# Vectors by channel: which queue loads them, and when, in a two-block transformer kernel

## What was changed

In `norm_turn` and `recurrence` ScalarE issues the loads of the vectors by channel, at the start of its own block, and SyncE begins with the rows. The broadcast row of `norm_turn` gets a semaphore of its own, and VectorE computes the gains after the first tile's normalisation instead of ahead of it. `nw` and `dd` of the output projection move to tiles that live through the whole mamba layer; a new block, `load_vectors`, has ScalarE issue their loads between the time-step phase and the input projection.

```diff
@@ norm_turn
             @block.sync
             def _(sp):
-                with nc.allow_non_contiguous_dma(reason="vectors by channel"):
-                    for i, s in enumerate(sets):
-                        for j, r in enumerate(s):
-                            if r is not None:
-                                sp.dma_start(cols[:, i, j], col_view(r, KD)).then_inc(c_in, 16)
                 if first:
-                    sp.dma_start(wrow[:, :], row_bcast(first[0])).then_inc(c_in, 16)
+                    sp.dma_start(wrow[:, :], row_bcast(first[0])).then_inc(w_in, 16)
...
+                with nc.allow_non_contiguous_dma(reason="vectors by channel"):
+                    for i, s in enumerate(sets):
+                        for j, r in enumerate(s):
+                            if r is not None:
+                                act.dma_start(cols[:, i, j], col_view(r, KD)).then_inc(c_in, 16)
                 for i in range(n):
                     act.wait_ge(x_in[i % 2], 16 * (i // 2 + 1))
...
-                v.wait_ge(c_in, 16 * (ncol + (1 if first else 0)))
-                for i, s in enumerate(sets):
...
+                def gains():
+                    v.wait_ge(c_in, 16 * ncol)
+                    for i, s in enumerate(sets):
...
                     v.tensor_scalar(xn[:, i % 2], x2[:, i % 2], rs[:, j:j + 1], None, ALU.mult).then_inc(xn_done, 1)
+                    if i == 0:
+                        gains()
@@ out_project_c
-                with nc.allow_non_contiguous_dma(reason="vectors by channel"):
-                    sp.dma_start(nw[:, :], col_view(A["m_norm_w"][0], kt)).then_inc(c_in, 16)
-                    for e in range(2):
-                        sp.dma_start(dd[e * 64:(e + 1) * 64, :], A["m_d"][0].rearrange("(a k e) -> e a k", a=1, e=2)[e].to_broadcast([64, kt])).then_inc(c_in, 16)
                 load_q(0)
...
-                act.wait_ge(c_in, 48)
+                act.wait_ge(vec_in, 48)
...
-                v.wait_ge(c_in, 48)
+                v.wait_ge(vec_in, 48)
@@ new
+def load_vectors(nc, A, nw, dd, vec_in):
+
+    with nc.Block() as block:
+        @block.scalar
+        def _(act):
+            with nc.allow_non_contiguous_dma(reason="vectors by channel"):
+                act.dma_start(nw[:, :], col_view(A["m_norm_w"][0], DI // P)).then_inc(vec_in, 16)
+                for e in range(2):
+                    act.dma_start(dd[e * 64:(e + 1) * 64, :], A["m_d"][0].rearrange("(a k e) -> e a k", a=1, e=2)[e].to_broadcast([64, DI // P])).then_inc(vec_in, 16)
@@ mamba_layer
                     mamba_steps(nc, C, A, S, hT, dt[:, :, :], la[:, :, :], tend, edec, cw)
+            load_vectors(nc, A, nw, dd, vec_in)
             mamba_inputs(nc, C, A, S, h1, h2, cw)
@@ recurrence
             @block.sync
             def _(sp):
-                with nc.allow_non_contiguous_dma(reason="logits by channel"):
-                    for l in range(2):
-                        for d in range(2):
-                            sp.dma_start(lg[:, l, d], col_view(A["hg_lb_logits_2"][l, d], HH)).then_inc(c_in, 16)
...
             @block.scalar
             def _(act):
                 ch = Chain(act, a_step)
+                with nc.allow_non_contiguous_dma(reason="logits by channel"):
+                    for l in range(2):
+                        for d in range(2):
+                            act.dma_start(lg[:, l, d], col_view(A["hg_lb_logits_2"][l, d], HH)).then_inc(c_in, 16)
```

More of the change, by code:

```diff
@@ L274, in norm_turn @@
         pt = f.ps("pt", [P, 2, KD, P])
-        c_in, x_in, v_chain, ss_done = f.sem("c_in"), f.sem2("x_in"), f.sem("v_chain"), f.sem("ss_done")
+        c_in, w_in, x_in, v_chain, ss_done = f.sem("c_in"), f.sem("w_in"), f.sem2("x_in"), f.sem("v_chain"), f.sem("ss_done")
         rs_done, p_chain, xn_done, turned = f.sem("rs_done"), f.sem("p_chain"), f.sem("xn_done"), f.sem("turned")
@@ L362, in _ @@
                 ch = Chain(v, v_chain)
-                v.wait_ge(c_in, 16 * (ncol + (1 if first else 0)))
-                for i, s in enumerate(sets):
[L365 to L369, removed]
+                def gains():
+                    v.wait_ge(c_in, 16 * ncol)
+                    for i, s in enumerate(sets):
+                        if s[1] is None:
+                            e = v.tensor_copy(gain[:, i], cols[:, i, 0])
+                        else:
+                            e = v.scalar_tensor_tensor(out=gain[:, i], in0=cols[:, i, 1], scalar=1.0, in1=cols[:, i, 0], op0=ALU.add, op1=ALU.mult)
+                        ch.done(e)
                 def evict(i):
@@ L388, in _ @@
                         v.wait_ge(rs_done, j + 1)
+                        if i == 0:
+                            v.wait_ge(w_in, 16)
                         if i >= 2:
@@ L540, in _, with out_project_c @@
                     g.wait_ge(stored[s], 16 * len(range(s, len(steps), NS)))
-def out_project_c(nc, name, C, A, S, w, tiles, dst):
+def out_project_c(nc, name, C, A, S, w, tiles, dst, nw, dd, vec_in):
     K = w.shape[0]
@@ L565, in out_project_c @@
         ms, rs = f.sb("ms", [P, n]), f.sb("rs", [P, n])
-        nw, dd = f.sb("nw", [P, kt]), f.sb("dd", [P, kt])
         acc = f.ps("acc", [P, 2, 2, HALF])
         ss = f.ps("ss", [P, n])
-        sems = ("c_in", "gates_in", "rounded", "w_split", "a_done", "a1_done", "a2_done", "q_mm", "sq_done", "t_done", "ss_mm", "v_chain", "y_done", "ms_done", "rs_done")
-        c_in, gates_in, rounded, w_split, a_done, a1_done, a2_done, q_mm, sq_done, t_done, ss_mm, v_chain, y_done, ms_done, rs_done = (f.sem(x) for x in sems)
+        sems = ("gates_in", "rounded", "w_split", "a_done", "a1_done", "a2_done", "q_mm", "sq_done", "t_done", "ss_mm", "v_chain", "y_done", "ms_done", "rs_done")
+        gates_in, rounded, w_split, a_done, a1_done, a2_done, q_mm, sq_done, t_done, ss_mm, v_chain, y_done, ms_done, rs_done = (f.sem(x) for x in sems)
         w_in, r_in, stored, q_in = f.sem2("w_in", RW), f.sem2("r_in"), f.sem2("stored"), f.sem2("q_in", RA)
@@ L2171, in _, with mamba_layer @@
                     p.wait_ge(stored[b], 16 * (NI // 2))
-def mamba_layer(nc, C, A, S, make_hT):
+def load_vectors(nc, A, nw, dd, vec_in):
[6 more added lines that the diff above has]
+                    act.dma_start(dd[e * 64:(e + 1) * 64, :], A["m_d"][0].rearrange("(a k e) -> e a k", a=1, e=2)[e].to_broadcast([64, DI // P])).then_inc(vec_in, 16)
+def mamba_layer(nc, C, A, S, make_hT, nw, dd, vec_in):
     with ExitStack() as c2:
@@ L3153, in normed @@
                   [(A["norm_w"][0], m(1, 0, 1), m(1, 0, 0)), (A["norm_w"][0], m(0, 0, 1), m(0, 0, 0))], hT, mod=(A, S))
-    mamba_layer(nc, C, A, S, normed)
-    out_project_c(nc, "m_out", C, A, S, A["m_out_w"][0], [(rows[i], m(1 if i < CT else 0, 0, 2)) for i in range(TT)], S["h1"])
+    with Phase(nc, "mv") as f:
+        nw, dd, vec_in = f.sb("nw", [P, DI // P]), f.sb("dd", [P, DI // P]), f.sem("vec_in")
+        mamba_layer(nc, C, A, S, normed, nw, dd, vec_in)
+        out_project_c(nc, "m_out", C, A, S, A["m_out_w"][0], [(rows[i], m(1 if i < CT else 0, 0, 2)) for i in range(TT)], S["h1"], nw, dd, vec_in)
 def second_layer(nc, C, A, S):
```

## What the kernel has to compute

```python
def rmsnorm(x, w):
    y = xf * lax.rsqrt(jnp.mean(xf * xf, axis=-1, keepdims=True) + EPS)
    return (y * w).astype(x.dtype)

in_lat = rmsnorm(h_lat, norm_w[i]) * (1.0 + scl[:, None]) + sh[:, None]      # before each mixer
in_ctx = rmsnorm(h_ctx, norm_w[i]) * (1.0 + sclc) + shc

# mamba mixer, d_skip is m_d (32 heads), norm_w is m_norm_w (2048)
def finish(y, xs, z):
    y = (y + dsk * xs).reshape(b_, L, M_DI)
    return rmsnorm(y * jax.nn.silu(z), norm_w) @ out_w

lb_table = jnp.cumsum(jax.nn.softmax(hg_lb_logits, axis=0), axis=0)          # gated recurrence
```

## Where the time went without the edit

| | us |
|---|---|
| median of 3 runs | 5493.89 |
| lowest, highest | 5488.27, 5495.88 |
| profiled execution, its own time | 5491.84 |
| its span | 5490.0 |
| PE busy | 4272.3 (78%) |
| DVE busy | 2497.6 (45%) |
| ACT busy | 1643.0 (30%) |
| POOL busy | 839.3 (15%) |

### Profiler output for the unedited kernel

How to read it: one execution, slowest core, us unless ns; L and a number is a source line. 1 busy time by engine, 2 the same in 40 slices (tenths; PEclk the granted TensorE clock), 3 DMA queues, 4 the chain that set the end, 5 groups by cost and what they waited for, 6 DMA issues and landing times. The chain is left out here.

```text
span 5490.0 us, 67412 instructions
## 1 busy us (share of the span) xinstructions
PE 4272.3 (78%) x26282; PEld 3317.4 (60%) x26282; DVE 2497.6 (45%) x4216; ACT 1643.0 (30%) x3032; POOL 839.3 (15%) x1046
## 2 busy tenths in 40 slices
PE   3799996996978899996668487537977786399994
PEld 1688885774763778885566477514554355366662
DVE  2355555996650376664421277545542241322222
ACT  3122222664120245553221355224422121011110
POOL 2000000110000120000100255322001100222321
PEclk7799997998989899998879788769997997599997
DMA  6222221223641000003422100110042125188895
GB/s 233 56 92 82 87 89 68 94 93 117 180 133 65 30 16 9 9 9 103 147 73 93 66 16 20 36 32 5 9 122 94 54 93 197 34 350 353 338 355 224
DMA packets 387082, 586.92 MB, mean 107 GB/s; under 512 B 102792, under 2 KB 278408, under 8 KB 361040
## 3 DMA queue, kind: packets, MB, share of 16 engines
q1 hardware_dynamic: 323472, 466.45, 25.1%
q0 software_dynamic: 56384, 116.11, 5.9%
q10 hardware_dynamic: 6912, 0.05, 0.1%
HBM read 586.70 MB, written 129.97 MB: 131 GB/s over the span
## 5 line engine op out<-in xcount | busy, mean ns | idle before, releaser
L1759 PE MATMUL mp_acc<-h0T,mp_w 128*128 128x512 f32 (+1 forms) x3456 | 664.0, 356 | 12.5 <-DVE mp_w L1815 12.5
L1759 PEld LDWEIGHTS mp_acc<-h0T,mp_w 128*128 128x128 f32 x3456 | 573.3, 190 | 103.3 <-DVE mp_w L1815 12.9
L1280 DVE TENSOR_REDUCE a_at_mx<-a_at_S 128x1 f32<-128x1280 f32 x128 | 191.0, 1492 | 193.2 <-PE a_at_S L1225 193.2
L414 PE MATMUL n_pt<-constants,n_xn 128*128 128x128 f32 x368 | 82.7, 402 | 196.4 <-DVE n_xn L397 196.3
L637 PE MATMUL m_out_acc<-m_out_w,m_out_a 128*128 128x512 f32 x864 | 204.3, 396 | 19.5 <-DVE m_out_a L699 19.5
L1822 DVE SCALAR_TENSOR_TENSOR mp_ca<-mp_u,m_cw,mp_ca 128x1284 f32<-128x1284 f32 x128 | 199.2, 1556 | 4.5
L414 PEld LDWEIGHTS n_pt<-constants,n_xn 128*128 128x128 f32 x368 | 67.2, 210 | 218.3 <-DVE n_xn L397 216.6
L1225 PE MATMUL a_at_S<-a_kT,a_qT 128*128 128x512 f32 (+1 forms) x768 | 180.9, 372 | 22.4 <-DVE a_at_pT L1267 2.6
L637 PEld LDWEIGHTS m_out_acc<-m_out_w,m_out_a 128*128 128x128 f32 x864 | 163.0, 190 | 57.3 <-DVE m_out_a L699 23.7
L3087 DVE SCALAR_TENSOR_TENSOR moe_sg<-moe_th,moe_gu 128x256 f32<-128x256 f32 x48 | 20.2, 421 | 389.8 <-ACT moe_th L3053 389.8
L1225 PEld LDWEIGHTS a_at_S<-a_kT,a_qT 128*128 128x128 f32 x768 | 135.9, 190 | 72.0 <-issue 46.9
(11 more groups left out here) (569 smaller groups left out, 9259.2 us busy)
## 6 DMA issues: line engine op xcount, KB each, us to landing
mw_gate<-in_moe_w_gate_dram SPq DMA_DIRECT2D x32, 2048.0 KB, 15.1
mw_up<-in_moe_w_up_dram SPq DMA_DIRECT2D x32, 2048.0 KB, 20.2
mw_down<-in_moe_w_down_dram SPq DMA_DIRECT2D x32, 2048.0 KB, 12.4
mp_w<-in_m_in_w_dram SPq DMA_DIRECT2D x48, 512.0 KB, 4.2
scratch_cv<-mp_cv POOLq DMA_DIRECT2D x32, 640.0 KB
n_xw<-in_mod_w_dram SPq DMA_DIRECT2D x8, 2048.0 KB, 11.1
scratch_sz<-mp_zo POOLq DMA_DIRECT2D x16, 640.0 KB, 3.7
ms_cx<-scratch_cv SPq DMA_DIRECT2D x8, 1280.0 KB, 6.1
```

What stands on the lines that cost most here:

```text
L414: e = pe.transpose(pt[:, i % 2, k], xn[:, i % 2, k * P:(k + 1) * P], C["ident"])
L1280: v.tensor_reduce(mx[:, i:i + 1], S[i % 2][:, :, :].rearrange("p b n -> p (b n)")[:, 0:nkeys], AX.X, ALU.max).then_inc(mx_done, 1)
L1759: mm = pe.matmul(pp[:, i % BANKS, 0:b - a], w[:, c % 2, k], h[:, k, a:b], start=(t == 0 and k == 0), stop=(t == 2 and k == KD - 1))
```

## Expected

The output projection's start was taken as bound by vector loads, then first piece, then weight split and products. Terms 20.5 + 3.7 + 3.7 + 1.2 + 1 - 1 - 3.5 gave 25.6 us less, taken as 25: 5469 us, range 5461 to 5481.

## On the chip

Change in run time: +0.26%.

| | us |
|---|---|
| before, median of 14 runs | 5491.4 |
| changed, median of 14 runs | 5504.03 (5499.48 to 5511.17) |
| ratio to before | 1.0026, 95% interval 1.0018 to 1.0033 |
| span of the profiled executions | 5490.0 before, 5498.1 changed |

The change made the kernel slower by 0.26%. A shift is the time of the same instruction after, less that before.

What follows compares the result with a forecast made beforehand.

Steps and rivals of the forecast that it cites:

- the silence before the output projection: Output projection start: small vector elements, mostly on one engine, hold up rows and weights; loading them earlier saves 20 to 21 us.
- The rival that the prediction named: Output projection: silence comes from first reads of freshly written scratch; only 2.3 us of issue won, 5496 us; no separate chance.
- the new block costs 2.5 to 3 us: Before the input projection: three issues and a handover cost this, plus perhaps 1 us as first weight loads share an engine.
- in the recurrence the logits land as before: Recurrence: the vector chain starts from the logits, which land unchanged, so the change wins nothing there.
- in the normalisations the row loads move ahead: Normalisations: rows start earlier, saving 3.7 us in each layer's, 0.4 in each of three, 1 in the last; ScalarE's issues hidden.
- contention taken off: Normalisations: small elements contending with rows take back perhaps 1 us of the gain.
- The sum: Whole kernel: 20.5 + 3.7 + 3.7 + 1.2 + 1 - 1 - 3.5 = 25.6 us less, taken as 25.

## Looking back

### Why the prediction was wrong

The prediction was 5469 us, faster with a chance of 0.92; measured were 5504.03 against 5491.4 before.

The main cause: the change won 21.0 us where the output projection starts and paid 21.5 us where the input projection starts, because the loads of the skip weights `dd` keep every queue without data for 16 us in each of the three places where they were tried. So its one large gain came to nothing, and what was left was the cost of small loads beside large ones on another queue, 9.4 us of it in the recurrence. Four runs show it. With the two vectors of the output projection back where they had been, and the new block gone, the kernel took 5507.54 us, no less than the changed one. With these two vectors loaded in the middle of the input projection instead of ahead of it the kernel took 5483.96 us, 20.1 less; with the recurrence's logits and the first normalisation's vectors back on SyncE's queue it took 5492.18 us, 11.8 less; with both, 5470.47 us.

Point by point:

- The step: the silence before the output projection is made by the vectors, mostly on one engine, and costs 20 to 21 us. The size was right: the stage's first operation came 5.7 us after the first issue instead of 26.7. Of the two vectors only the skip weights `dd` do it: with their load left out and the other vector's kept, there was no silence at the input projection. With `dd` filled from a source that does not repeat from partition to partition there was none either, and the kernel took 5487.52 us, 16.5 less than the changed one. The rival that the prediction named, first reads of freshly written scratch, is ruled out, since those reads stayed and the wait went.
- The step: the new block costs 2.5 to 3 us, and perhaps 1 us more because the first weight loads of the input projection share an engine with the small elements. This is the step that failed. The block did cost 2.9 us, but the weight loads were late by 18.7, not 1. The prediction held that a slow load on one queue leaves transfers of another queue nearly alone. The trace shows 16 us with 0 GB/s and a DMA share of 0.05 while 512 KB pieces of weights stood issued on the other queue. The evidence was at hand: in the kernel before, nothing moved from 1302 to 1318 us although about 15 engines' worth of time was free and rows were issued; the prediction did not ask what held them on one queue, nor whether it would hold another queue. The picture of rows that wait behind the elements on their own queue gave the right 20 to 21 us at the output projection, but was too narrow: a load on the other queue waits as well.
- The step: in the recurrence the logits land as before, so nothing changes. They were issued at the same point of the stage, but landed 9.4 us later, as rows of 512 KB and 2 MB went out beside them on SyncE's queue. With SyncE issuing them ahead of the rows again, their reader started 3.8 us after their first issue instead of 13.3, and with the first normalisation's vectors also back the kernel was 11.8 us faster.
- The step: in the normalisations the row loads move ahead, and ScalarE's issues are hidden behind its wait for rows. The rows did move ahead, and in four of the six it paid: 1.3 us in the second layer's (3.7 forecast), 0.4 and 0.6 in the two of the cross attention, 2.1 before the experts (1 forecast); the second block's mixer took 0.1 us more. The issues were not hidden where there are six of them: in the second layer's they held ScalarE until 1625.56 and its first square started at 1625.60, 6.7 us after the first issue, where it had been 8.0. Its rows alone would have let it start near 1623.2 (an estimate: 4.3 us from their issue, as before), 2.4 us earlier, and 2.4 is what this term missed. In the first layer's it failed: beside 4 MB of weights the six issues took ScalarE 17.9 us instead of SyncE's 4.2, and the stage grew by 5.2 us. How much of the 5.2 is due to that is open: with these loads back on SyncE's queue the stage took 94.4 and 92.7 us in two kernels, against 94.55 to 96.35 in the five that left them on ScalarE's, and 91.1 before.
- The sum: the forecast was 25.6 us less. Terms that came out about as forecast: the 21.0, the block's 2.9, and 4.3 us in the five other normalisations together (4.9 forecast, contention taken off). Missed: 17.7 at the input projection, 9.4 in the recurrence, and 8.9 in the first normalisation (3.7 less forecast, 5.2 more measured). Together that is 36.0 us, which turns 25.6 less into 10.4 more; the profiled executions differ by 8.1 and the medians by 12.6.

The Trainium skill, DMA: Bandwidth & Descriptors, section Issuing engines are not separate DMA queues, says that transfers started from ScalarE, SyncE or GpSimd end up on the same 16 DMA engines and interleave, so that another issuer saves only issue time. The recurrence and the first normalisation agree with the first half (logits read 13.3 us after their issue instead of 3.9, at a DMA share of up to 1.10). Around the loads of `dd` nothing interleaved: 0 GB/s on every queue from 212 to 228 us. The second half did not hold either where the issues took ScalarE 17.9 us in place of SyncE's 4.2. There the measurement decides.

### What to carry to other kernels

A stretch in which transfers are issued and nothing moves may have one owner, as here the loads of `dd`: find the transfer that makes it (leave it out once) before moving anything, and then move it to where the next load is buffered, not just ahead. Another issuing engine is not another path: small loads that someone waits for first should go out before the megabytes, whichever queue these use; here the logits' reader started 3.9 us after their issue that way, and 13.3 us beside the large rows. And when a load is put on a compute engine's queue, count that its issue can hold the engine while the DMA engines are full: six issues held ScalarE for 17.9 us, at a DMA share of 0.99 to 1.10 from 45 to 59 us.

### What the runs showed of the hardware

- Two loads of 1024 elements of 4 bytes each, with a source that is the same for all 64 partitions, kept all queues without data for 16 us (212 to 228 us), at a DMA share of 0.04 to 0.05. With as many elements, on as many partitions, from a source that moves from partition to partition, the first weights landed 4.8 us after their issue, about as without any `dd` (4.6). A packet took about as long in both (7 and 8 ns of one engine's time, an estimate from 1649 packets at 4.5% of 16 engines in 16 us and 1366 at 71.9% in 1 us). The share looks like one of 16 engines; that it is one, and what stops the others, no view here shows.
- A row of 4 KB that is loaded to all 128 partitions landed 4.1 us after its issue in the changed kernel, and 137 to 377 GB/s flowed meanwhile (2710 to 2714 us).
- The Trainium skill, DMA: Bandwidth & Descriptors, section Rules for kernel authors, says that the number of engines follows from the slowest dimension larger than 1 of both sides, and that a leading broadcast of c copies, c under 16, confines a load to c engines. As the kernel writes the loads of `dd`, that dimension is 64 on both sides, and the share was still 0.05; the measurement decides.
- Six issues of vectors took 4.2 us of an engine's time ahead of large loads, 17.9 us beside 4 MB of them, and 6.6 us beside 512 KB rows (second layer's normalisation, 1618.91 to 1625.56).
